# Expert layers regrouped from 27 to 23 units, with gate and up weights in one transfer and all rows fetched by indirect transfers

### What is the reference?

```python
def step(acc, xs):                      # once for each block of rows of one expert
    e, rt, rw = xs
    xb = xf[rt]                                              # rows of the tokens
    hb = jax.nn.silu(xb @ w_gate[e]) * (xb @ w_up[e])        # 1024 -> 256
    yb = (hb @ w_down[e]).astype(F32) * rw[:, None]          # 256 -> 1024
    return acc.at[rt].add(yb), None

# moe_ffn: sigmoid scores, top 6 of 64 within the best groups of experts
routed = routed_experts(xf, topi, topw, w_gate, w_up, w_down)
shared = (jax.nn.silu(xf @ sh_gate) * (xf @ sh_up)) @ sh_down
return (routed + shared).reshape(B, S, D)
```

### What was edited?

The 64 experts are spread over 23 units: 10 HALVES, 9 FOUR and 4 MOST, where there were 12 HALVES, 5 FOUR and 10 MOST. No unit takes its rows by one-hot matmuls. Gate and up weights of an expert lie side by side in HBM and come, from the second unit on, in one transfer of 2 MiB with rows of 16 KB, into two neighbouring buffers of a ring of 14. Both are filled again when the unit's up product is done. Twelve transfers instead of ten are for the fixed experts of the first two units. The space for the fourteenth buffer comes from a smaller scratch area for the descriptors of GpSimd's transfers. The part of the shared expert's gate that ran inside the first unit runs ahead of it.

```diff
-BODY = (HALVES, FOUR, MOST, MOST, HALVES)
-BODIES = 5
-UNITS = 1 + len(BODY) * BODIES + 1
+STATIC = 2
+KINDS = (HALVES,) * STATIC + (HALVES, FOUR, MOST, FOUR) * 4 + (HALVES, HALVES, FOUR, HALVES, HALVES)
+UNITS = len(KINDS)
...
-RING = 13
+RING = 14
...
 def one_hot(u):
-    return len(BODY) < u < UNITS - 3 and (u - 1) % len(BODY) in ONE_HOT_PLACES
+    return False
...
-    ARENA_N = 19608
+    ARENA_N = 19608 + WSLOT
...
-    LOADS = gate_up_loads(0, unit_kind(0)) + [x for u in range(1, UNITS) for x in
-                                              gate_up_loads(u, unit_kind(u)) + down_loads(u - 1, unit_kind(u - 1))]
+    LOADS = gate_up_loads(0, unit_kind(0)) + gate_up_loads(1, unit_kind(1)) + down_loads(0, unit_kind(0))
+    LOADS += down_loads(1, unit_kind(1)) + gate_up_loads(2, unit_kind(2))
+    LOADS += [x for u in range(3, UNITS) for x in gate_up_loads(u, unit_kind(u)) + down_loads(u - 1, unit_kind(u - 1))]
...
+    def both(n):
+        which, u, x = LOADS[n]
+        return u > 0 and which < 2
...
             def fill(n, src):
-                sp.dma_start(ring_slot(n % RING, at), src).then_inc(experts_landed[L][n % RING], 16)
+                width = 2 if both(n) else 1
+                slots = ring_slots(n % RING, width, at).rearrange("p s w -> p (s w)")
+                sp.dma_start(slots, src).then_inc(experts_landed[L][n % RING], 16)
...
-                if n >= RING:
-                    w0, u0, x0 = LOADS[n - RING]
-                    sp.wait_ge(PE.sem, used(w0, x0, ("unit", L, u0 + (w0 == 2))))
-                elif n >= 9:
-                    epoch, use = dense_at.get(at + n - 9, (0, 1))
-                    sp.wait_ge(PES[epoch].sem, use)
+                for m in range(n, n + 1 + both(n)):
+                    if m >= RING:
+                        sp.wait_ge(PE.sem, freed(m - RING))
+                    elif m >= 10:
+                        epoch, use = dense_at.get(at + m - 10, (0, 1))
+                        sp.wait_ge(PES[epoch].sem, use)
                 fill(n, src)
...
-        nc = bacc.Bacc("TRN2", target_bir_lowering=False, num_devices=1)
+        nc = bacc.Bacc("TRN2", target_bir_lowering=False, num_devices=1, dynamic_dma_scratch_size=8192)
```

More of the change, by code:

```diff
@@ L40 @@
 FOUR, HALVES, MOST = (0, 1, 2, 3), (0, 0, 1, 1), (0, 0, 0, 1)
-BODY = (HALVES, FOUR, MOST, MOST, HALVES)
-BODIES = 5
-UNITS = 1 + len(BODY) * BODIES + 1
+STATIC = 2
+KINDS = (HALVES,) * STATIC + (HALVES, FOUR, MOST, FOUR) * 4 + (HALVES, HALVES, FOUR, HALVES, HALVES)
+UNITS = len(KINDS)
+N_FIRST, N_MOST = 2 * STATIC, KINDS.count(MOST)
+N_HALF = 2 * (KINDS.count(HALVES) - STATIC)
+assert N_FIRST + 2 * N_MOST + N_HALF + 4 * KINDS.count(FOUR) == NE
 MORE_TABLES, SHARED_UP, SHARED_DOWN = 2, 3, 4
@@ L46 @@
 NU = UNITS + NOV // 2 + 2
-RING = 13
+RING = 14
 OUTSIDE = 512
-ONE_HOT_PLACES, AHEAD_OF_DOWN = (1, 2, 3), 2
 def rpe_bucket(dist):
@@ L69, in unit_kind @@
 def unit_kind(u):
-    return HALVES if u in (0, UNITS - 1) else BODY[(u - 1) % len(BODY)]
+    return KINDS[u]
 def one_hot(u):
-    return len(BODY) < u < UNITS - 3 and (u - 1) % len(BODY) in ONE_HOT_PLACES
+    return False
 def fetches(u):
@@ L83, in groups @@
 def groups():
-    n_first, n_most, n_half = 4, 2 * BODIES, 4 * BODIES
-    ranks = {"first": iter(range(n_first)), 3: iter(range(n_first, n_first + n_most)),
-             2: iter(range(n_first + n_most, n_first + n_most + n_half)), 1: iter(range(n_first + n_most + n_half, NE))}
+    starts = [N_FIRST, N_FIRST + N_MOST, N_FIRST + N_MOST + N_HALF, NE]
+    ranks = {"first": iter(range(N_FIRST)), 3: iter(range(starts[0], starts[1])),
+             2: iter(range(starts[1], starts[2])), 1: iter(range(starts[2], starts[3]))}
     out = []
@@ L93, in groups @@
             if x not in rank:
-                rank[x] = next(ranks["first" if u < 2 else kind.count(x)])
+                rank[x] = next(ranks["first" if u < STATIC else kind.count(x)])
             out.append((u, x, rank[x], g - kind.index(x)))
@@ L142, in shape_constants @@
     e = np.arange(NE)
-    first = 2 * len(HALVES[::2])
-    key = np.where(e < first, 1e6 - 32768 * e, -e)
+    key = np.where(e < N_FIRST, 1e6 - 32768 * e, -e)
     c["key_row"], c["key_col"] = np.broadcast_to(key[None], (P, NE)), np.concatenate([key, key])[:, None]
@@ L543, in build @@
     M_HB, M_HM = ar.get(2, P), ar.get(256)
-    AHEAD = ARENA_N - 3 * WSLOT
+    AHEAD = ARENA_N - 4 * WSLOT
     SHD = area(AHEAD - WSLOT, 2, D)
@@ L553, in summed, with ring_slots @@
         return PS[:, c // 2, c % 2 * S:(c % 2 + 1) * S]
-    def weights(L, e):
-        return [io["experts"][L, e, which] for which in range(3)]
-    def ring_slot(r, at):
+    def ring_slots(r, n, at):
         if r < 6:
[L561 to L564, removed]
+            return WM[:, r:r + n]
+        if r < 10:
+            return AR[:, AHEAD + (r - 6) * WSLOT:AHEAD + (r - 6 + n) * WSLOT].rearrange("p (s w) -> p s w", s=n)
+        r = (at + r - 10) % dense.depth
+        return WD[:, r:r + n]
@@ L566, in gate_up_loads @@
     def gate_up_loads(u, kind):
-        return [(which, u, x) for which in range(2) for x in sorted(set(kind))]
+        if u == 0:
+            return [(which, u, x) for which in range(2) for x in sorted(set(kind))]
+        return [(which, u, x) for x in sorted(set(kind)) for which in range(2)]
     def down_loads(u, kind):
         return [(2, u, x) for x in sorted(set(kind))]
-    LOADS = gate_up_loads(0, unit_kind(0)) + [x for u in range(1, UNITS) for x in
-                                              gate_up_loads(u, unit_kind(u)) + down_loads(u - 1, unit_kind(u - 1))]
+    LOADS = gate_up_loads(0, unit_kind(0)) + gate_up_loads(1, unit_kind(1)) + down_loads(0, unit_kind(0))
@@ L574, in build @@
+    LOADS += down_loads(1, unit_kind(1)) + gate_up_loads(2, unit_kind(2))
+    LOADS += [x for u in range(3, UNITS) for x in gate_up_loads(u, unit_kind(u)) + down_loads(u - 1, unit_kind(u - 1))]
     LOADS += down_loads(UNITS - 1, unit_kind(UNITS - 1))
     MORE_AT = len(LOADS) - 8
-    def weights_at(L, e):
-        return [io["experts"][L, bass.ds(e, 1), which].rearrange("o p w -> (o p) w") for which in range(3)]
+    assert RING % 2 == 0 and all(LOADS[n][0] == 0 and LOADS[n + 1][0] == 1 for n in range(4, len(LOADS), 2) if LOADS[n][0] < 2)
@@ new lines, in both, with landings, fixed_source @@
+    def both(n):
+        which, u, x = LOADS[n]
+        return u > 0 and which < 2
+    def landings():
+        counts, out = [0] * RING, []
+        for n in range(len(LOADS)):
+            r = n % RING - (both(n) and n % 2)
+            counts[r] += 0 if both(n) and n % 2 else 16
+            out.append((r, counts[r]))
+        return out
+    LANDINGS = landings()
+    def fixed_source(L, n):
+        which, u, x = LOADS[n]
+        if both(n):
+            return io["gate_up"][L, 2 * u + x]
+        return io["down"][L, 2 * u + x] if which == 2 else io["gate_up"][L, 2 * u + x, :, which * WSLOT:(which + 1) * WSLOT]
@@ L581, in repeat, with listed_source @@
+    def listed_source(L, n, e):
+        return (io["gate_up"] if both(n) else io["down"])[L, bass.ds(e, 1)].rearrange("o p w -> (o p) w")
     @contextmanager
@@ L1404, in moe_layer @@
             PE.up(by_group(groups_of, 0, M_RKT, M_ONE[0:NE]), "ranks by group", L)
-            shared_part(gate, product, 1, 3, 5)
+            shared_part(gate, product, 1, 3, 6)
             def first_x(half):
@@ L1425, in moe_layer @@
             PE.up(mm(groups_of[:, 8 * UNITS:12 * UNITS], index, M_ONE[0:NE]), "by group", L)
+            shared_part(gate, product, 1, 6, 7)
             te.wait_ge(AC.sem, AC.of("weights turned", L))
@@ L1428, in moe_layer @@
             PE.up(by_group(o, 0, M_TURN[:, S:2 * S], M_ONE[0:NE]), "group weights", L)
+            PE.up(shared_part(gate, product, 1, 7, DC), "shared gate", L)
+            used()
             first_x(1)
@@ L1433, in moe_layer @@
             numbers("numbers 0", L)
-            def rest_of_gate():
-                PE.up(shared_part(gate, product, 1, 5, DC), "shared gate", L)
-                used()
             def chosen(half, what, u):
@@ L1469, in gate_up @@
                     PE.up(m, *what, g)
-                    if fresh and g == 0:
-                        rest_of_gate()
             def down(kind, slots, what):
@@ L1495, in slot @@
                     n = LOADS.index((which, u if which < 2 else u - 1, x))
-                    te.wait_ge(experts_landed[L][n % RING], 16 * (n // RING + 1) + extra)
-                    return ring_slot(n % RING, free)
+                    r, count = LANDINGS[n]
+                    te.wait_ge(experts_landed[L][r], count + extra)
+                    return ring_slots(n % RING, 1, free)[:, 0]
                 return slot
@@ L1534, in unit @@
                     shared_up()
-                ahead = one_hot(u + 1) and u > SHARED_UP and (u - 1) % len(BODY) == AHEAD_OF_DOWN
+                ahead = one_hot(u + 1) and u > SHARED_UP
                 if ahead:
```

(54 more changed lines are left out.)

### Where does the old version spend its time?

The page is one execution under the profiler, slowest core; times in us unless marked ns, Lnnn a source line. Parts: engine busy times, 40 slices in busy tenths (PEclk is TensorE's granted clock), DMA queues, the critical chain, the costliest instruction groups (busy, mean ns, idle before and its releaser), DMA issues.

```text
span 2566.2 us, 49502 instructions
## 1 busy us (share of the span) xinstructions
PE 2491.3 (97%) x21018; PEld 1941.2 (76%) x21018; DVE 1124.9 (44%) x2378; ACT 505.5 (20%) x1106; POOL 300.6 (12%) x221
## 2 busy tenths in 40 slices
PE   9999999999999999999999999999999899999998
PEld 6787789997888898988866666655888766666655
DVE  4546449975456379952331111113574321111112
ACT  3323312102333122001310110102342210111102
POOL 0000026730000046520000000000000000000000
PEclk9999999999999999999999999999999899999999
DMA  6223356773233476755389999996321589999995
GB/s 224 83 99 115 115 191 252 279 274 125 94 115 115 148 275 241 311 201 221 151 351 419 415 419 419 419 419 266 132 99 51 221 344 418 413 420 419 419 419 215
DMA packets 97322, 662.58 MB, mean 258 GB/s; under 512 B 13437, under 2 KB 14989, under 8 KB 19024
## 3 DMA queue, kind: packets, MB, share of 16 engines
q1 hardware_dynamic: 90880, 647.82, 63.2%
q0 software_dynamic: 5936, 11.30, 1.2%
q10 hardware_dynamic: 288, 0.31, 0.0%
HBM read 665.65 MB, written 4.19 MB: 261 GB/s over the span
## 4 chain that ended last, share of the span: by engine, by line
PE 85%; DMA 8%; DVE 6%; ACT 1%; issue 1%; POOL 0%; DVEq 0%; SPq 0%; ACTq 0%
PE PS L603 81%; PE PS L608 4%; DMA wmoe<-in_experts 3%; DMA wdense<-in_dense 2%; DVE wmoe L1729 2%; DMA wdense<-in_experts 2%; ACT AR L2631 1%; DVE wmoe L1930 1%; DVE wmoe L1932 1%; DMA wmoe<-in_ada 0%; DVE AR L1930 0%; POOL wmoe L3187 0%; DVE AR L1932 0%; DMA X<-in_xT 0%; ACT X L2631 0%
## 5 line engine op out<-in xcount | busy, mean ns | idle before, releaser
L603 PE MATMUL PS<-H,wdense 128*128 128x256 f32 (+5 forms) x2464 | 513.6, 366 | 9.7 <-DVE AR L1958 6.4
L603 PEld LDWEIGHTS PS<-H,wdense 128*128 128x128 f32 (+2 forms) x2464 | 419.2, 189 | 82.0 <-issue 15.8
L603 PE MATMUL PS<-AR 128*128 128x128 f32 (+14 forms) x4592 | 466.3, 314 | 15.0 <-ACT AR L2631 9.1
L2631 ACT ACTIVATE AR<-PS 128x256 f32<-128x256 f32 (+11 forms) x433 | 185.6, 437 | 1292.0 <-PE PS L603 895.9
L603 PEld LDWEIGHTS PS<-AR 128*32 128x32 f32 (+5 forms) x4592 | 321.4, 145 | 129.1 <-issue 68.8
L603 PE MATMUL PS<-wmoe,AR 128*32 128x256 f32 (+4 forms) x3280 | 345.7, 416 | 6.7 <-DMA wmoe<-in_experts 5.5
L603 PE MATMUL PS<-AR,wdense 128*128 128x256 f32 (+3 forms) x1472 | 284.9, 350 | 2.2 <-DVE AR L2377 2.2
L603 PE MATMUL PS<-AR,CST 128*128 128x256 f32 (+3 forms) x1096 | 272.0, 388 | 12.6 <-ACT AR L2631 12.6
L603 PEld LDWEIGHTS PS<-AR,wdense 128*128 128x128 f32 x1472 | 245.2, 192 | 33.0 <-DVE AR L2377 3.1
L603 PE MATMUL PS<-wdense,AR 128*32 128x256 f32 (+7 forms) x2112 | 256.9, 421 | 5.6 <-DMA wmoe<-in_experts 3.0
L603 PEld LDWEIGHTS PS<-wmoe,AR 128*32 128x32 f32 (+2 forms) x3280 | 167.4, 120 | 117.8 <-issue 53.4
(11 more groups left out here) (314 smaller groups left out, 2075.0 us busy)
## 6 DMA issues: line engine op xcount, KB each, us to landing
wmoe<-in_experts SPq DMA_DIRECT2D x180, 1024.0 KB, 18.7
wdense<-in_dense SPq DMA_DIRECT2D x172, 1024.0 KB, 4.9
wdense<-in_experts SPq DMA_DIRECT2D x114, 1024.0 KB, 19.0
AR<-in_experts SPq DMA_DIRECT2D x90, 1024.0 KB, 19.9
wmoe<-in_ada SPq DMA_DIRECT2D x48, 1024.0 KB, 8.4
AR<-in_dense SPq DMA_DIRECT2D x4, 1024.0 KB, 8.3
tokens<-AR POOLq DMA_DIRECT2D x4, 512.0 KB, 4.1
wdense<-in_dense SPq DMA_DIRECT2D x2, 768.0 KB, 9.4
```

Of the source, the lines that this page charges most:

```text
L603: return te.matmul(out, lhsT, rhs, start=start, stop=stop, skip_group_check=True)
L2631: return ac.activation(dst, src, f, bias=bias, scale=scale)
```

### How long did it take before?

| what | value |
|---|---|
| median of 3 runs | 2566.75 us (2565.29 to 2573.26) |
| profiled execution: own time, span | 2567.52 us, 2566.2 us |
| TensorE (PE) busy, share of the span | 2491.3 us, 97% |
| data moved | 662.58 MB, 258 GB/s over the span |
| expert transfers | 180 + 114 + 90, each 1024.0 KB |
| their time from issue to landing, median | 18.7, 19.0 and 19.9 us |
| indirect transfers of rows | 34, median 8.6 us to landing |

### What did the forecast say?

The prediction took the expert layers to become purely DMA-bound, 201 MB at 420 GB/s being 479 us. Its terms, -2.5 - 3 - 5 + 3 = -7.5 us a layer, -15 us for both, gave 2552 us, range 2530 to 2572.

### Faster or slower?

About level: a run takes 0.48% more time than it did.

The changed kernel takes 2579.56 us (2576.13 to 2590.21, 7 runs) against 2567.03 us (7 runs): 1.0048 times, 95% interval 1.0031 to 1.0064, so slower by about 12.5 us. The profiled execution took 2579.56 us, its span is 2578.1 us (2566.2 before).

What follows compares the result with a forecast made beforehand.

Steps and rivals of the forecast that it cites:

- The layer became DMA-bound: Each expert layer: expected purely DMA-bound, 201 MB of weights at 420 GB/s being 479 us, with TensorE waiting mostly in FOUR units.
- four units fewer without one-hot matmuls: Each layer: about 65 us less TensorE work, plus the one-hot matmuls of 11 units; by itself no shorter layer.
- the way to about 2580 us that was named as the strongest: Last unit at half clock, 12 us a layer, or an extra 6 MiB turn, 15 us; slower overall had chance 0.17.
- the price of the rows: Each layer: about six more indirect transfers of at most 0.5 MB, part of them empty, cost 3 us.
- Rows of 16 KB: Weight transfers of each layer: packets halved for two thirds of the bytes, estimated 1% of 479 us, 5 us less.
- The fourteenth buffer: Before a layer's units begin: one more buffer filled while DMA engines are under half busy, 1.05 MB, 2.5 us less.
- The end of the layer: Last unit of each layer: starts as its gate and up land, 10 us before transfers end, about 3 us less.
- The sum: Each layer: -2.5 - 3 - 5 + 3 = -7.5 us; -15 us for both layers.

### Why the forecast of a gain was wrong

"Layer" is here the time from the start of its second unit to the start of its last one, in one profiled execution of each kernel.

**The main cause.** The forecast was 2552 us, the measured time 2579.56. In the changed kernel an expert layer is bound by its DMA bytes, and fetching the rows of all units by indirect transfers adds 4.8 MB to them (16.09 against 11.30 MB on GpSimd's queue). With the one-hot matmuls put back in nine units of each layer the changed kernel took 2564.76 us in place of 2579.56, and a layer 447.8 us in place of 456.7. That turns the loss into a small gain (0.9974 of the kernel before). That it is the transfers and not TensorE was shown in both directions. With the same matmuls added but the transfers kept, the kernel took 2581.41 us. With the transfers of one layer skipping nearly all rows, and TensorE's work unchanged, that layer fell from 457.1 to 441.1 us. Nor does TensorE wait for the rows to land: between those two starts the changed kernel's chain of waits passes through no transfer of rows.

**What was right.** The layer became DMA-bound, and four units fewer without one-hot matmuls, 155 us of TensorE's busy time in all, brought no time by themselves: with part of that work added back the kernel took 2581.41 us, about the same. TensorE waits and its granted clock falls to 0.83 to 0.90 in most 50 us stretches, a mean between its two levels of 1.2 and 2.4 GHz. That costs next to nothing: the layer that skipped its rows was short (441.1 us) at a clock of 0.88, and with the one-hot matmuls added beside the transfers it was long (458.5 us) at 0.93. So the way to about 2580 us that was named as the strongest, a last unit at half clock or an extra turn, had the right time and the wrong cause, which is luck. The last unit's first product took 10.56 us, against 10.49 before, and no extra turn ran. One reading was wrong, but no term of the sum rests on it: that a unit takes TensorE 16.3 us, whatever its kind. From 1308.79 us on, four units of the kernel before take 15.6, 17.1, 22.9 and 22.6 us.

**The step that failed first: the price of the rows.** "About six more indirect transfers of at most 0.5 MB, part of them empty: 3 us" was put in each layer. There were seven more, 2.4 MB, whose bytes alone are 5.7 us at 420 GB/s. 3 us at that rate are only 1.3 MB: more than half of the added places were taken to be empty. But a layer has 256 x 6 = 1536 rows of 4 KB, 6.3 MB, however they are spread, and 11 of 27 units had taken theirs by one-hot matmuls, which is an estimate of 2.6 MB. Taking nine transfers back (2.3 MB) measured 8.9 us a layer. Against the kernel that does the one-hot matmuls too and keeps the transfers, so with the same work on TensorE, it is 11.2 (459.0 to 447.8, the former from a somewhat long execution). The part beyond the bytes goes with the rate of all bytes in mid-layer: 417 to 420 GB/s with the rows of all units, 422 to 423 without most of them. In the changed kernel the drops of the rate stand in short stretches and not evenly (410 GB/s from 1550 to 1600 us, 417 to 424 in the other stretches from 1350 to 1750); which mechanism makes them is not settled. The clock is not it: with the one-hot matmuls added and the rows kept it was 0.93, and the rate 419.

**Rows of 16 KB.** Forecast: 5 us less in each layer, by a rate 1% higher. With the transfers split again into 1 MiB, in rows of 8 KB, a layer took 461.9 us on average, 5.2 more. The ratios of the whole times (1.0066 against 1.0048) make it only 2 to 3, so the size is uncertain, and the way was not the forecast one. The rate in mid-layer was no lower, 420 against 418; the loss stood at the end of the layer, where the last but one unit waited for the down weights that it needs. A rate 1% higher than before (422 against 418) shows once the extra row transfers are gone; that the longer rows make it was not shown.

**The fourteenth buffer.** Forecast: 2.5 us less in each layer, as more is loaded ahead. More was loaded ahead (205 against 173 GB/s from 1250 to 1300), and given back right behind it. SyncE's transfers of the changed kernel, start us, us:

```profile
1321.10 2.63 SPq L3342 DMA_DIRECT2D AR<-in_gate_up  x2
1340.41 1.44 SPq L3342 DMA_DIRECT2D wdense<-in_down  x2
```

For 16 us nothing is issued. The next transfer goes into the buffer of the second unit's down weights, which were loaded early, ahead of the third unit's gate and up, and are read late: that down product ends at 1340.22 (the matmuls of the chain that start at 1328.30 and take 11.93 us). By 1400 us the changed kernel had moved 42.34 MB since 1270, the kernel before 44.66 (sums over stretches of 10 us). Its second unit had started 3.9 us later, which is 1.6 MB of the difference; the other 0.7 MB are 1.6 us lost. Putting a FOUR unit third, or splitting the transfers, left the gap. That the place of those down weights in the order makes it was read from the trace and not tried.

**The end of the layer.** Forecast: 3 us less, as the last unit would start when its gate and up land, ten us ahead of the last transfer's end. It does start when they land (1749.79 plus 18.99 us, then 1768.92), but the transfers end near 1776: seven us ahead, as before, so nothing was gained.

**The sum.** Forecast was -7.5 us a layer, measured +6.5, which is 14.0 apart. The rows measured +8.9 where +3 was put: 5.9 of the 14.0. The other 8.1 are gains that did not come. With the one-hot units back, and so about the bytes of rows of the kernel before (11.49 against 11.30 MB), a layer is 447.8 us against 450.2: all the rest of the change is worth 2.4 us, where 10.5 were forecast. Taken one by one that rest is -5.2 for the pairs and +1.6 at the start; about 1 us is not accounted for. Terms of 1 to 2 us are no more than readings of single executions, and those of the changed kernel spread from 2576.13 to 2590.21 us. The measured time lies above the range of 2530 to 2572 for both reasons: the term against the change was sized at a third of what it measured, and of the three for it the fourteenth buffer and the earlier last unit brought nothing.

### What carries over to other kernels?

Where two limits stand side by side, work taken from one engine is worth only what the other limit lets through; first ask what the change adds to the limit that stays. In the DMA-bound layers here a gather by matmul fell into TensorE's waits and cost next to nothing (2581.41 against 2579.56 us with the matmuls added), and the same gather by DMA cost its bytes and more. Price such a gather by the rows that move, not by the number of transfers. A deeper ring, filled in a fixed order, should help only as far as that order matches the order of freeing: here a buffer loaded early and read late held up the fills behind it for 16 us, as read from the trace.

### What did the runs show of the hardware?

Indirect transfers of rows beside a full queue of weights cost more than their bytes: 6.04 MB in one layer cost 16 us (14.4 by their bytes at 420 GB/s), and 2.3 MB a layer cost 8.9 us (5.5 by their bytes). The rate of all bytes with and without them differs by only 1% (418 against 423 GB/s). A layer got its 16 us back though GpSimd's queue kept its 7952 packets: the bytes cost the time.

The row transfers also land later in the kernels with longer rows of weights: the median is 10.4 us in the changed kernel with rows of 16 KB, 8.6 us with the weights in rows of 8 KB and the same 48 row transfers. Over all kernels here it is 9.8 to 10.4 us with 16 KB and 8.6 us with 8 KB. The Trainium skill, in "DMA: Bandwidth & Descriptors", section "Queues, rings and completion order", states that each DMA engine goes round the queues it has work for and drains a whole packet of one before it switches. These medians agree in direction; no run here shows the packets of one engine.
